# Seven expert turns written out on four engines, and the first weight slab ahead of the memory rows

### Which function is being tuned?

```python
def mem_kv(mem, w_kv):
    kv = jnp.einsum('bmd,de->bme', mem, w_kv)
    ...
def swiglu(x, w_gu, w_down):
    F = w_down.shape[-2]                     # 3584
    gu = x @ w_gu                            # (.., 1024) @ (1024, 7168)
    return (jax.nn.silu(gu[..., :F]) * gu[..., F:]) @ w_down

def moe_swiglu(x, w_router, w_gu, w_down):
    ...
    for e in range(N_EXP):                   # 8
        y = y + combine[..., e:e + 1] * swiglu(x, w_gu[e], w_down[e])
    return y
...
    for i in range(DEPTH):                   # 2
        proj = x @ (a_w_in if i == 0 else b_w_in)
        ...
```

### Which lines change?

The chip's loop over experts 0 to 6 becomes a loop of the program that writes the kernel: the seven turns stand one behind the other in the code of SyncE, ScalarE, VectorE and TensorE, and the turn number is a constant in each. In the order of SyncE's first transfers, the memory rows move from ahead of the first weight slab, `("in", 0, 6)`, to just behind it.

```diff
                     sp.dma_start(as_slab(ring[slot], k, cols), src).then_inc(landed[slot], 16)
+                    if what == ("in", 0, 6):
+                        sp.dma_start(memrows[0], a["mem_prompt"][0].rearrange("(t p) d -> p t d", p=P)).then_inc(sig("mem0_landed"), 16)
...
             sp.dma_start(xrows[0:NS, TT, :], a["x_sample"].rearrange("b t d -> (b t) d")).then_inc(sig("x_landed"), 16)
-            sp.dma_start(memrows[0], a["mem_prompt"][0].rearrange("(t p) d -> p t d", p=P)).then_inc(sig("mem0_landed"), 16)
             mixer_slabs(0)
...
-            with sp.Fori(0, NE - 1) as e:
+            for e in range(NE - 1):
                 for off in range(AHEAD, UNITS + AHEAD):
...
-            with act.Fori(0, NE - 1) as e:
+            for e in range(NE - 1):
                 for off in range(2, UNITS + 2):
                     after_unit(e, off)
                     unit_hi(e, off + SPLITS)
...
-            with dve.Fori(0, NE - 1) as e:
+            for e in range(NE - 1):
                 for off in range(2, UNITS + 2):
                     after_expert_unit(e, off)
                     unit_lo(e, off + SPLITS)
...
-            with pe.Fori(0, NE - 1) as e:
+            for e in range(NE - 1):
                 for u in range(2, TURN):
                     expert_unit(e, u, e + 1)
```

### What does the profiler show before the change?

The page is one execution under the profiler, slowest core; times in us unless marked ns, Lnnn a source line. Parts: engine busy times, 40 slices in busy tenths (PEclk is TensorE's granted clock), DMA queues, the critical chain, the costliest instruction groups (busy, mean ns, idle before and its releaser), DMA issues.

```text
span 1778.2 us, 23233 instructions
## 1 busy us (share of the span) xinstructions
PE 1687.4 (95%) x8756; PEld 1404.2 (79%) x8757; DVE 1243.9 (70%) x1173; ACT 952.2 (54%) x831; POOL 88.2 (5%) x105
## 2 busy tenths in 40 slices
PE   7999788899999999989999999999999999999994
PEld 4687667699999878758888888888888888888873
DVE  2348455465655622458888888888888888889896
ACT  0334122243333233137777777777777777777762
POOL 3100230000000000010000000000000000000200
PEclk8999799999999998989999999999999999999997
DMA  6633220478886541349999999999999999999990
GB/s 225 208 112 111 82 68 13 135 267 303 292 252 197 175 154 48 134 182 377 376 360 401 371 368 391 370 377 381 357 398 372 366 392 370 374 380 373 384 374 27
DMA packets 217428, 484.51 MB, mean 272 GB/s; under 512 B 7606, under 2 KB 38475, under 8 KB 217315
## 3 DMA queue, kind: packets, MB, share of 16 engines
q1 hardware_dynamic: 205648, 439.99, 68.1%
q0 software_dynamic: 10880, 41.36, 6.8%
q10 hardware_dynamic: 830, 2.21, 0.3%
HBM read 452.43 MB, written 31.24 MB: 272 GB/s over the span
## 4 chain that ended last, share of the span: by engine, by line
PE 89%; DVE 6%; issue 3%; ACT 2%; DMA 0%; DVEq 0%; ACTq 0%; SPq 0%
PE ps L1917 85%; PE ps L1914 4%; DVE split_w L1266 2%; DVE sb L1266 1%; ACT split_w L1147 1%; DVE sb L1823 0%; ACT sb L1194 0%; DMA sb<-in_x_sample 0%; ACT sb L1211 0%; DVE sb L1889 0%; DVE sb L1897 0%; DVE sb L1898 0%; DVE sb L1607 0%; DVE sb L1814 0%; ACT sb L1056 0%
## 5 line engine op out<-in xcount | busy, mean ns | idle before, releaser
L1266 DVE TENSOR_TENSOR split_w<-half_slots,split_w 128x2048 fp32r<-128x2048 f32 x330 | 753.0, 2290 | 183.6 <-ACT split_w L1147 104.7
L1917 PE MATMUL ps<-split_w,split_xe 128*128 128x512 f32 x2688 | 638.5, 393 | 7.5 <-DVE split_w L1266 6.8
L1147 ACT ACTIVATE split_w<-half_slots 128x2048 fp32r<-128x2048 f32 x288 | 551.4, 1920 | 167.9 <-PE ps L1917 167.6
L1917 PEld LDWEIGHTS ps<-split_w,split_xe 128*128 128x128 f32 x2688 | 500.1, 188 | 115.8 <-DVE split_w L1266 11.4
L1917 PE MATMUL ps<-sb 128*128 128x264 f32 (+10 forms) x2000 | 431.9, 377 | 34.6 <-DVEq L1526 8.0
L1917 PEld LDWEIGHTS ps<-sb 128*128 128x128 f32 (+6 forms) x2000 | 325.7, 193 | 130.5 <-issue 72.1
L1917 PE MATMUL ps<-split_w,split_he 128*128 128x512 f32 x1344 | 316.6, 391 | 3.0 <-DVE split_he L1266 3.0
L1917 PEld LDWEIGHTS ps<-split_w,split_he 128*128 128x128 f32 x1344 | 252.6, 189 | 56.5 <-DVE split_he L1266 4.1
L1917 PE MATMUL ps<-x_hi,split_w 128*128 128x264 f32 x896 | 164.2, 285 | 3.1 <-DVE x_lo L1266 3.1
L1917 PEld LDWEIGHTS ps<-x_hi,split_w 128*128 128x128 f32 x896 | 139.6, 190 | 3.4 <-issue 3.4
L1064 ACT ACTIVATE split_w<-half_slots 128x2048 fp32r<-128x2048 f32 x42 | 80.3, 1914 | 93.7 <-PE ps L1917 93.7
(11 more groups left out here) (232 smaller groups left out, 614.1 us busy)
## 6 DMA issues: line engine op xcount, KB each, us to landing
half_slots<-in_moe_w_gu SPq DMA_DIRECT2D x184, 1024.0 KB, 6.9
half_slots<-in_moe_w_down SPq DMA_DIRECT2D x104, 1024.0 KB, 7.6
late_half<-in_moe_w_gu SPq DMA_DIRECT2D x40, 1024.0 KB, 7.0
half_slots<-in_ffn_w_gu SPq DMA_DIRECT2D x28, 1024.0 KB, 6.4
half_slots<-in_ffn_w_down SPq DMA_DIRECT2D x14, 1024.0 KB, 6.2
sb<-in_a_w_in SPq DMA_DIRECT2D x6, 2048.0 KB, 8.4
sb<-in_w_out SPq DMA_DIRECT2D x4, 2048.0 KB, 7.8
x_sent_rows<-sb POOLq DMA_DIRECT2D x4, 2048.0 KB, 12.1
```

Source lines behind the costliest of these rows:

```text
L1147: act.activation(split_w[:, off % SPLITS, 0, :], halves[half], ACT.Copy).then_inc(sig("unit_hi"), 1)
L1266: return dve.tensor_tensor(o, x0, x1, op)
L1917: return pe.matmul(o, l, r, start=start, stop=stop)
```

### What were the times without the change?

| what | value |
|---|---|
| median of 3 runs | 1777.67 us (1774.49 to 1778.34) |
| the profiled execution: time, span | 1780.01 us, 1778.2 us |
| mean granted TensorE clock, share of full speed | 0.971 |
| busy share of the span: TensorE, VectorE, ScalarE | 95%, 70%, 54% |
| moved from and to memory | 484.51 MB, 272 GB/s over the span |
| TensorE busy, 924.60 to 1017.60 us (inside one turn) | 92.87 of 93.00 us |
| transfer engines' share in that stretch, GB/s | 1.00, 375 |
| GB/s from 3 to 12 us, slices of 1.5 us | 401, 411, 376, 226, 334, 339 |

### What was expected?

The prediction took TensorE to bound the expert stage, stopping once a turn. It summed 4.8 us from the turns and 2.8 us from the start to 7.6 us, forecasting 1770.1 us, between 1765.0 and 1777.0.

### Faster or slower?

Faster: a run takes 0.88% less time than it did.

The changed kernel took 1761.26 us (median of 4 runs, 1759.83 to 1764.81); the kernel before 1778.01 us (median of 4, 1774.49 to 1779.15). The ratio is 0.9912 (95% interval 0.9892 to 0.9932): 12 to 19 us faster. The two profiled executions lie 3.5 us further apart than the medians, 1778.2 and 1758.0 us of span: the one before took 1780.01 us, above its median, and the one after was the shortest of its four.

The account below looks back on a forecast made before the run.

Parts of the forecast that it names:

- the table load in ScalarE's loop: Expert loop: Silu table load of 1.28 us where the loop turns, seven in all, makes TensorE stand 0.80 us.
- six turns at 0.80 us, 4.8 us: Between the seven written-out experts: six turns each lose their 0.80 us TensorE stop, 4.8 us gained.
- The first turn: Entry to the first expert: one Silu load still needed, since Silu follows another function there; no gain counted.
- The wait at the start, 2.8 us: First projection: slab ahead of the 1 MB memory rows lands near 12 us, not 14.71; 2.8 us, carried to the end.
- that waiting was all the start would give back: Kernel start: only the 2.8 us from the earlier slab was counted in the 7.6 us sum.
- Instruction fetching, the feared loss: Expert stage: seven experts each stand 2 us for instructions, 14 us lost, about 1784 us; held unlikely, slower 0.07.

### Why was the prediction wrong: the turns sized too small, the clock left out?

The kernel became 16.75 us faster by the medians (1778.01 to 1761.26; 15.6 by the ratio, 12 to 19), where 7.6 us were forecast: 4.8 from the turns of the loop and 2.8 from the start.

- **The main cause, the table load in ScalarE's loop, was named rightly; it is worth 7.9 us in the trace.** In the loop ScalarE loaded its Silu table at the head of each of seven turns, 1.28 us, and TensorE stood for it, 0.75 to 0.81 us by its records. With ScalarE's loop alone written out the kernel was 7.5 to 14.2 us faster (ratio 0.9939); with the three other loops written out and ScalarE's kept nothing changed (1.0003); with two loads put back at six turns of the written-out kernel TensorE stood again and the ratio to the kernel before was 1.0086.
- **The first step that failed: the term "six turns at 0.80 us, 4.8 us" was sized too small; the six turns measured 7.0 us.** The 0.80 us was the idle time in TensorE's bracket, which begins at the modelled end of overlapped matmuls. From start to start a turn lost 1.17 us.
- **The first turn was left out, 0.9 us.** The prediction took the first load as staying, so as worth nothing. It stayed, but moved ahead of ScalarE's wait for TensorE, and 0.89 us were won there. With the six turns that makes 7.9 us.
- **The wait at the start, 2.8 us, was right: it measured 2.66 us** (first projection at 12.05 us for 14.71), and it was carried on.
- **The second step that failed: that waiting was all the start would give back.** TensorE's clock was not priced. Before, after its 3.44 us stop, TensorE ran at a granted clock of 0.57 of full speed from 14.0 to 17.5 us, and at 0.51 to 0.58 in three more stretches of 3.5 us up to 56 us; after, in one. The first projection alone took 12.59 us before and 11.02 after. With the slab moved alone the kernel was 5.7 us faster (3.0 to 8.2), and with TensorE only kept busy during the same wait, the slab no earlier, 2.5 us (0.2 to 4.6). The trace had it: the granted clock of that stretch was to be read in the kernel before.
- **Instruction fetching, the feared loss, did not appear.** 0.48 MB more were fetched, and the three loops written out beside ScalarE's cost nothing (1.0003).

With the two waits as they measured, 7.9 + 2.7, the sum would have been 10.6 us and the forecast about 1767 us. The 6.2 us beyond that belong to the clock and to chance as far as the runs show, and they do not part the two cleanly. The mean granted clock of the 22 runs of the kernel before is 0.9736, of the changed kernel's four 0.9755; among the 22, the ten at 0.975 or above took 4.3 us less than the eight at 0.972 or below, about 1.2 us for a thousandth, so the higher clock is worth some 2 us, an estimate. Chance is in it too: in three sets of runs the kernel before had medians of 1778.01, 1775.57 and 1774.03 us, and the changed kernel was set against the highest. The parts agree with the whole only within this scatter: ScalarE's loop alone and the slab alone make 10.8 + 5.7 = 16.5 us by their ratios and 8.6 + 4.1 = 12.7 by their medians.

The two profiled executions differ by more, 20.2 us of span, since their clock also differs at places that the change does not touch: 22 matmuls from 215 us on took 7.82 us before and 4.60 after, and the last 24 of the experts 7.36 and 5.74. In the seven traces those last 24 took 5.73 to 5.78 us in four and 7.32 to 7.40 in three, with and without the change.

### What carries over to other kernels?

In a loop on the chip, look at the head of the body for work that every turn repeats and that straight-line code does once: here ScalarE's table load, seven times in the loop and once written out. (That it was repeated because the state at the body's entry is not known beforehand is the likely reason; no run shows it.) Writing out that one engine's loop won back the loop's whole part. And price a stop of TensorE from start to start, then look at the clock behind it: with two table loads put at each turn, stops of 2.8 us cost 1.5 us more in clock.

### What did the runs show of the hardware?

A stop of 0.80 us by the records left the clock at 1.00 at every turn; one of 2.30 us brought it down to 0.57 to 0.67 over the next 3.5 us, at each of six turns. The profile's column of the granted clock can miss a low stretch near the start: with ScalarE's loop alone written out it reads 1.00 from 14.0 to 17.5 us, though TensorE got through only 7 matmuls there, where it does 17 or 18 at full clock; the pace of the matmuls is the surer sign. Two switches of ScalarE's table with one operation between them took 2.80 us in all (906.95 to 909.75): the 1.283 us of each load, the 0.20 us of the operation, and under 0.02 us from one to the next. The Trainium skill ("ScalarE: Activation LUTs", section "What ACT_TABLE_LOAD costs") gives the same ~1283 ns for the load, and ~1380 ns more for a drain at each switch; that second part does not show at these loads, and the measurement decides. In the loop the long body was hardly fetched anew: from 1020 to 1700 us the kernel before shows 3 instruction packets, the changed one 34.
